# Expert loop over sets of four, six ring places, and 256-column gate and up products folded by a matrix

### What is the reference?

```python
def hierarchical_moe(h, w_group, b_group, w_expert, b_expert, w_gate, w_up, w_down):
    ...
    _, grp = lax.top_k(g_logits, 1)
    ...
    top_v, top_i = lax.top_k(e_in, TOP_K_IN_GROUP)
    gates = p_grp[:, None] * jax.nn.softmax(top_v, axis=-1)
    ...
    def expert_block(args):
        xb, e = args
        return (jax.nn.silu(xb @ w_gate[e]) * (xb @ w_up[e])) @ w_down[e]
    ...
    out = jnp.zeros((N + 1, D_), F32).at[row_tok].add(ys.astype(F32) * row_gate[:, None])[:N]
```

### What does the change do?

- The gate and up products have 256 moving columns in place of 128. Chunks of even and odd number go to different row groups of the result, so that each holds a part; ScalarE (gate) and VectorE (up) copy the parts to SBUF, and a product with the matrix `fold` adds the two parts and turns the result over at once. Silu and the product act on the turned form.
- TensorE's loop body is one set of four experts. xT[0] is the one place that the products read; the next set is gathered into xT[1] and copied. spread and pick_gated have one buffer each.
- After the first eight experts the ring has six places, `LOOP_AT`, each with a semaphore of its own.

```diff
+SET_LOADS = 3 * SET
+LOOP_AT = (8, 7, 0, 1, 2, 3)
+LOOP_RING = len(LOOP_AT)
...
+        fold=np.kron(np.eye(2), np.tile(np.eye(SLOTS), (2, 1))),
...
@@ sync @@
+            def load_set(first_expert, experts_before):
+                for n in range(SET_LOADS):
+                    if n < LOOP_RING:
+                        wait_used(SET_LOADS - LOOP_RING + n, experts_before - SET)
                     else:
-                        wait_used(n - RING, experts_before)
-                    load(n, first_expert)
+                        wait_used(n - LOOP_RING, experts_before)
+                    load_loop(n, first_expert)
...
-            with sp.Fori(2, EXPERTS // RING) as turn:
-                load_turn(turn * RING, turn * RING)
+            with sp.Fori(RING // SET + 1, EXPERTS // SET) as s:
+                load_set(s * SET, s * SET)
...
@@ tensor @@
+            def fold_parts(part, to):
+                for c in range(2):
+                    last = mm(to[:, 2 * P + c * 2 * SLOTS:2 * P + (c + 1) * 2 * SLOTS], part[:, c * P:(c + 1) * P],
+                              const("fold"), start=True, stop=True)
+                return last
...
                         for k in range(CHUNKS):
-                            for j in range(FQ):
-                                last = mm(bank[2 + u % 2][SLOTS * j:SLOTS * (j + 1), what * P:(what + 1) * P],
-                                          xT[:, b, k, SLOTS * e:SLOTS * (e + 1)],
-                                          ring[:, piece_of(n, first_turn), k * FF + j * P:k * FF + (j + 1) * P],
-                                          start=(k == 0), stop=(k == CHUNKS - 1))
+                            if what == e == 0 and k % 4 == 0 and not (first_turn and done == 0):
+                                pe.wait_ge(xT_moved, sets * 2 + (k // 4 - 1))
+                            for h in range(2):
+                                row = SLOTS * (2 * h + k % 2)
+                                last = mm(bank[2 + what][row:row + SLOTS, 0:2 * P],
+                                          xT[:, 0, k, SLOTS * e:SLOTS * (e + 1)],
+                                          ring[:, piece_at(n), k * FF + h * 2 * P:k * FF + (h + 1) * 2 * P],
+                                          start=(k < 2), stop=(k >= CHUNKS - 2))
...
-                    pe.wait_ge(hidden_done, done + 1)
-                    tr(bank[4][:, 0:P], hidden, ident).then_inc(hiddenT_psum, 1)
-                    if e == 1:
+                    pe.wait_ge(gate_copied, done + 1)
+                    fold_parts(gate_part, bank[2]).then_inc(gateT_psum, 1)
+                    if e == SET - 1:
...
+                    pe.wait_ge(up_copied, done + 1)
+                    fold_parts(up_part, bank[3]).then_inc(upT_psum, 1)
...
-            expert_pass(0, True)
-            with pe.Fori(1, passes) as it:
-                expert_pass(it, False)
+            for s in range(RING // SET):
+                set_pass(s, True)
+            with pe.Fori(RING // SET, passes * 2) as s:
+                set_pass(s, False)
...
@@ scalar @@
-                    act.wait_ge(up_psum, done + 1)
-                    fn(hidden_gate, bank[2 + u % 2][:, 0:P], ACT.Silu).then_inc(silu_done, 1)
-                    act.wait_ge(hiddenT_psum, done + 1)
-                    fn(hiddenT, bank[4][:, 0:P], ACT.Copy).then_inc(hiddenT_done, 1)
+                    act.wait_ge(gate_psum, done + 1)
+                    fn(gate_part, bank[2][:, 0:2 * P], ACT.Copy).then_inc(gate_copied, 1)
+                    act.wait_ge(gateT_psum, done + 1)
+                    fn(hidden_gate, bank[2][:, 2 * P:3 * P], ACT.Silu).then_inc(silu_done, 1)
...
@@ vector @@
+                    dve.wait_ge(up_psum, done + 1)
+                    ve.tensor_copy(up_part, bank[3][:, 0:2 * P]).then_inc(up_copied, 1)
                     dve.wait_ge(silu_done, done + 1)
-                    ve.tensor_tensor(hidden, hidden_gate, bank[2 + u % 2][:, P:2 * P], ALU.mult
+                    dve.wait_ge(upT_psum, done + 1)
+                    ve.tensor_tensor(hiddenT, hidden_gate, bank[3][:, 2 * P:3 * P], ALU.mult
                                      ).then_inc(hidden_done, 1)
...
-                    store_xT(e, 1 - b)
+                    store_xT(e)
+                    if e == SET - 1:
+                        dve.wait_ge(xT_done, done + (SET + 1))
+                        for half in range(2):
+                            chunks = slice(4 * half, 4 * half + 4)
+                            ve.tensor_copy(xT[:, 0, chunks, :], xT[:, 1, chunks, :]).then_inc(xT_moved, 1)
```

More of the change, by code:

```diff
@@ L59 @@
                bias=GROUPS + EXPERTS, first8=GROUPS, first64=EXPERTS, slot=SLOTS, round_start=MAX_ROUNDS, earlier=P // 2,
-               logmult=SEQ, router=CHUNKS * P)
+               logmult=SEQ, fold=2 * SLOTS, router=CHUNKS * P)
 COLS, _at = {}, 0
@@ L197, in trunk @@
         x2T = smalls[:, scratch_at:scratch_at + D].rearrange("p (c s) -> p c s", c=CHUNKS)
+        gate_part = smalls[:, scratch_at:scratch_at + 2 * P]
+        up_part = smalls[:, scratch_at + 2 * P:scratch_at + 4 * P]
         N_PROB = 6
@@ L208, in trunk @@
         pick = region_k.rearrange("p (b t s) -> p b t s", b=16, t=TILES)[:, 8:10]
-        pick_gated = region_k.rearrange("p (b t s) -> p b t s", b=16, t=TILES)[:, 10:12]
-        spread = region_k.rearrange("p (b t s) -> p b t s", b=16, t=TILES)[:, 12:14]
+        pick_gated = region_k.rearrange("p (b t s) -> p b t s", b=16, t=TILES)[:, 10]
+        spread = region_k.rearrange("p (b t s) -> p b t s", b=16, t=TILES)[:, 12]
         hidden_gate = region_k[:, 14 * 512:14 * 512 + P]
-        hidden = region_k[:, 14 * 512 + P:14 * 512 + 2 * P]
         hiddenT = region_k[:, 14 * 512 + 2 * P:14 * 512 + 3 * P]
@@ L302, in trunk @@
         ring_in = [sem(f"ring_in{s}") for s in range(RING)]
+        loop_in = [sem(f"loop_in{s}") for s in range(LOOP_RING)]
         tables_ready = sem("tables_ready")
@@ L357, in trunk @@
         xT_done = sem("xT_done")
+        xT_moved = sem("xT_moved")
         gate_psum = sem("gate_psum")
@@ L361, in trunk @@
         hidden_done = sem("hidden_done")
-        hiddenT_psum = sem("hiddenT_psum")
-        hiddenT_done = sem("hiddenT_done")
+        gate_copied = sem("gate_copied")
+        up_copied = sem("up_copied")
+        gateT_psum = sem("gateT_psum")
+        upT_psum = sem("upT_psum")
         spread_psum = sem("spread_psum")
@@ L498, in wait_used, with load_loop @@
                 sp.wait_ge((gate_psum, up_psum, down_psum)[what], experts_before + (e + 1))
[L500 to L504, removed]
-                    else:
-                        wait_used(n - RING, experts_before)
-                    load(n, first_expert)
+            def load_loop(n, first_expert):
+                sp.dma_start(ring[:, LOOP_AT[n % LOOP_RING], :], source(n, first_expert + matrix_of(n)[0])
+                             ).then_inc(loop_in[n % LOOP_RING], 16)
+            def load_set(first_expert, experts_before):
+                for n in range(SET_LOADS):
+                    if n < LOOP_RING:
+                        wait_used(SET_LOADS - LOOP_RING + n, experts_before - SET)
+                    else:
+                        wait_used(n - LOOP_RING, experts_before)
+                    load_loop(n, first_expert)
             sp.wait_ge(score_done, 2 * GROUP_UNITS)
@@ L528, in _ @@
                 load(n, 0, first_turn=True)
-            for n in range(LOADS):
-                if n < RING:
-                    wait_used(last_held(n), 0)
-                else:
-                    wait_used(n - RING, RING)
-                load(n, RING)
-            with sp.Fori(2, EXPERTS // RING) as turn:
-                load_turn(turn * RING, turn * RING)
+            for n in range(SET_LOADS):
+                if n < LOOP_RING:
+                    wait_used(last_held(LOOP_AT[n]), 0)
+                else:
+                    wait_used(n - LOOP_RING, RING)
+                load_loop(n, RING)
+            with sp.Fori(RING // SET + 1, EXPERTS // SET) as s:
+                load_set(s * SET, s * SET)
             sp.wait_ge(routing_done, 1)
@@ L541, in _ @@
                 with sp.Fori(1, rounds) as r:
-                    with sp.Fori(0, EXPERTS // RING) as turn:
-                        load_turn(turn * RING, r * EXPERTS + turn * RING)
+                    with sp.Fori(0, EXPERTS // SET) as s:
+                        load_set(s * SET, r * EXPERTS + s * SET)
             for t in range(TILES):
@@ L811, in combine @@
             def combine(t, half, b, to):
-                return mm(bank[to][:, :], spread[:, b, t, :], y_rows[:, b, half * 512:(half + 1) * 512],
+                return mm(bank[to][:, :], spread[:, t, :], y_rows[:, b, half * 512:(half + 1) * 512],
                           start=True, stop=True).then_inc(combine_psum, 1)
@@ L817, in _, with set_pass, piece_at @@
             pe.wait_ge(first_half_in, 3 * 16)
[L819 to L825, removed]
```

(76 more changed lines are left out.)

### What does the profiler show before the change?

The page is one execution under the profiler, slowest core; times in us unless marked ns, Lnnn a source line. Parts: engine busy times, 40 slices in busy tenths (PEclk is TensorE's granted clock), DMA queues, the critical chain, the costliest instruction groups (busy, mean ns, idle before and its releaser), DMA issues.

```text
span 1235.1 us, 30106 instructions
## 1 busy us (share of the span) xinstructions
PE 985.8 (80%) x13378; PEld 710.8 (58%) x13378; DVE 371.7 (30%) x870; ACT 260.4 (21%) x630; POOL 93.9 (8%) x95
## 2 busy tenths in 40 slices
PE   8999999998997667677677777777777587668777
PEld 7777777776665545454454554554555455445454
DVE  5666446446222212121212121221222121212123
ACT  7445554454111101110111101111101110111010
POOL 0001443441000000000000000000000000000000
PEclk9999999998999998999989999998998998979898
DMA  8212124508999999999999999999999999999983
GB/s 305 103 69 68 70 77 196 205 13 322 427 426 426 427 426 426 426 426 426 427 426 425 426 428 425 425 426 428 425 426 426 427 425 426 426 427 425 425 379 157
DMA packets 36101, 428.82 MB, mean 347 GB/s; under 512 B 3968, under 2 KB 4096, under 8 KB 11008
## 3 DMA queue, kind: packets, MB, share of 16 engines
q1 hardware_dynamic: 35968, 426.73, 82.4%
HBM read 424.62 MB, written 2.10 MB: 345 GB/s over the span
## 4 chain that ended last, share of the span: by engine, by line
PE 46%; DMA 44%; issue 4%; DVE 3%; ACT 3%; SPq 0%; DVEq 0%
DMA ring<-w_down 41%; PE bank L853 8%; PE bank L874 6%; PE bank L812 6%; PE bank L807 6%; PE bank L560 4%; PE bank L562 4%; PE bank L561 4%; DMA ring<-w_up 2%; PE bank L639 1%; PE bank L652 1%; PE bank L668 1%; PE bank L715 1%; PE bank L777 1%; DVE slot_lo L1097 1%
## 5 line engine op out<-in xcount | busy, mean ns | idle before, releaser
L853 PE MATMUL bank<-ring,regions 128*32 128x128 f32 x8192 | 252.2, 277 | 67.5 <-DMA ring<-w_up 61.5
L853 PEld LDWEIGHTS bank<-ring,regions 128*32 128x32 f32 x8192 | 220.5, 111 | 134.3 <-DMA ring<-w_up 72.5
L874 PE MATMUL bank<-ring,regions 128*32 128x256 f32 x2048 | 163.4, 465 | 90.0 <-DMA ring<-w_down 70.5
L874 PEld LDWEIGHTS bank<-ring,regions 128*32 128x32 f32 x2048 | 80.0, 128 | 146.6 <-issue 101.5
L812 PE MATMUL bank<-regions 128*128 128x512 f32 x272 | 137.0, 630 | 28.3 <-issue 28.3
L807 PEld LDWEIGHTS bank<-regions 128*128 128x128 f32 x1024 | 129.3, 205 | 35.0 <-issue 35.0
L807 PE MATMUL bank<-regions 128*128 128x128 f32 x1024 | 141.5, 295 | 0.0
L1372 DVE COPY regions<-bank 32x256 f32<-32x256 f32 x128 | 54.3, 424 | 289.1 <-PE bank L874 288.3
L1070 ACT ACTIVATE regions<-bank 128x128 f32<-128x128 f32 x64 | 17.7, 277 | 540.9 <-PE bank L853 540.9
L1354 DVE TENSOR_TENSOR regions<-regions,bank 128x512 f32<-128x512 f32 x136 | 93.3, 687 | 70.5 <-PE bank L812 68.8
L1368 DVE TENSOR_TENSOR regions<-regions,bank 128x128 f32<-128x128 f32 x64 | 18.4, 287 | 290.8 <-ACT regions L1070 290.8
(11 more groups left out here) (147 smaller groups left out, 828.1 us busy)
## 6 DMA issues: line engine op xcount, KB each, us to landing
ring<-w_gate SPq DMA_DIRECT2D x64, 2048.0 KB, 37.1
ring<-w_up SPq DMA_DIRECT2D x63, 2048.0 KB, 36.6
ring<-w_down SPq DMA_DIRECT2D x62, 2048.0 KB, 35.3
ring<-w_pairs SPq DMA_DIRECT2D x24, 512.0 KB, 4.2
ring<-w_down SPq DMA_DIRECT2D x4, 1024.0 KB, 7.2
ring<-x_turned SPq DMA_DIRECT2D x8, 256.0 KB, 6.9
ring<-w_pairs SPq DMA_DIRECT2D x8, 256.0 KB, 7.0
regions<-x SPq DMA_DIRECT2D x4, 512.0 KB, 11.0
```

The lines of the kernel that those rows point to most:

```text
L853: last = mm(bank[2 + u % 2][SLOTS * j:SLOTS * (j + 1), what * P:(what + 1) * P], xT[:, b, k, SLOTS * e:SLOTS * (e + 1)], ring[:, piece_of( ...
L874: last = mm(bank[6][SLOTS * q:SLOTS * (q + 1), 0:256], hiddenT[:, SLOTS * j:SLOTS * (j + 1)], ring[:, piece_of(n_down, first_turn), j * D ...
```

### How long did it take before?

| what | value |
|---|---|
| median of 3 runs (lowest to highest) | 1236.61 us (1235.6 to 1238.57) |
| the profiled execution, its own time | 1237.22 us |
| its span | 1235.1 us |
| TensorE matmul busy | 985.8 us, 80% |
| TensorE weight load busy | 710.8 us, 58% |
| VectorE busy | 371.7 us, 30% |
| ScalarE busy | 260.4 us, 21% |
| HBM read | 424.62 MB |
| instructions | 30106 |

### What was expected?

The prediction took the DMA stream of expert weights to bound the kernel from about 300 to 1200 us. Less code and the added copies summed as 1236.6 - 2.1 + 0.3 = 1234.8 us, range 1231 to 1239.

### Faster or slower?

Change in run time: -1.5%.

| | us |
|---|---|
| before, median of 4 | 1236.11 (1233.68 to 1238.57) |
| changed, median of 4 | 1217.74 (1214.05 to 1218.31) |
| ratio, 95% interval | 0.9845 (0.9825 to 0.9866) |
| the profiled execution after: its time, its span | 1218.31, 1216.5 |

The account below looks back on a forecast made before the run.

Parts of the forecast that it names:

- The stream of weights bounds the kernel, and the compute engines only use slack: From about 300 to 1200 us: DMA engines 0.99 to 1.01 busy, an expert's TensorE chain near 10.7 us against 14.8 us of DMA.
- 28% fewer TensorE records, so 28% less code to fetch: Per expert about 116 of some 420 TensorE records go; 0.28 x 0.8% x 920 us = 2.1 us less.
- up to 4.8 us of TensorE's time for each added loop turn: A second loop turn per eight experts: up to 4.8 us of issue, claimed to fit in TensorE's slack.
- The instruction queue takes 0.8% of the engines' time, over 920 us: Code fetches' share of DMA engine time, the base of the 2.1 us saving.
- The two added VectorE copies cost 0.3 us at the end: At the end, copies stand ahead of the last additions, which end 0.7 us after the combines; most hides, +0.3 us.
- Six ring places may be too few, and the DMA queue runs nearly dry, 1245 us: Strongest way to slower: TensorE stalls at doubled loop turns, 14 turns lose 0.5 to 1 us each; slower had chance 0.15.

### Why was the prediction wrong?

The forecast was 1234.8 us (1231 to 1239), no clear change; measured were 1217.74 us.

**The main cause.** TensorE's loop body of eight experts was fetched anew at every turn, by the DMA engines that the weights keep saturated; the body of four experts is not fetched again (58 instruction packets in 600:1100 before, none after). Lengthening only the loop of the changed kernel back to eight experts gave 1229.72 us, with 90 instruction packets in the whole execution instead of 26. So the length of the loop alone is worth 12.0 of the 18.4 us, (1229.72 - 1217.74) / (90 - 26) = 0.19 us per packet.

The other 6 us no run isolates. Between the changed kernel with the long loop and the kernel before (1235.17 us on the same chip) lie 5.5 us and 31 packets, as 256-column products make the body shorter. In the profiled executions 1.6 us of it are the granted clock at the very end; what is left is 0.13 us per packet. Issuing each 256-column product as two of 128 columns within the short loop changed nothing (1217.64 us), so it is not the products by themselves. No run shortened the loop of the kernel before and nothing else.

**"The stream of weights bounds the kernel, and the compute engines only use slack": right.** The DMA engines are 1.01 busy before and after. Idle products of 6.9 us on TensorE at each loop turn cost nothing (1217.74 us), and 128-column products in place of 256-column ones cost nothing either. What this step left out is that the code comes over the same DMA engines.

**"28% fewer TensorE records, so 28% less code to fetch": the first step that failed.** The fetch was reckoned in proportion to the instructions carried out. It depends on whether one turn of the loop stays in TensorE's instruction memory: 79% of the packets went, and in 600:1100 all of them, 58 before and none after. (The share itself was miscounted: the pages have 57 matmul and 57 weight-load records fewer per expert, of some 360 in the rows of the loop and not 420, 32%; that changes the term by 0.3 us.) The forecast also allowed up to 4.8 us of TensorE's time for each added loop turn; the changed kernel shows no wait at its turns at all (0.0 us ahead of the combines, with which a turn begins).

The size of a turn can be estimated from rows. Before, 58 packets in 500 us are about 14 in the 119 us that eight experts take, some 225 KB. With the loop of the changed kernel at eight experts 43 packets came in 500 us, about 10 a turn, 165 KB, so its four-expert body is about 83 KB. The whole executions agree: with the long loop TensorE goes through 16 bodies of four experts (two ahead of the loop, seven turns of two), with the short one it fetches three (two ahead and the loop's own). If each is fetched whole, 13 more bodies are 64 more packets, 4.9 packets or 81 KB each, the size found from the middle. So the whole body is fetched at each turn.

With 128-column products in the short loop 32 packets came in place of 26, for three bodies, so two packets, about 32 KB, are added to each, in all about 115 KB, and it is still not fetched again. So the limit lies between about 115 and 165 KB. The Trainium skill, "Runtime: NRT & Kernel Launch", section "Instruction fetch mechanics", gives TensorE 128 KiB of instruction memory, refilled in blocks of 16 KiB; 128 KiB lies between these two estimates, and the packets are of 16 KiB. By the same section of the Trainium skill the cost of crossing such a block is mostly hidden; here, with the DMA engines 1.01 busy, it was 0.19 us of kernel time per block, and the measurement decides.

**"The instruction queue takes 0.8% of the engines' time, over 920 us": the second step that failed.** All of it would have been 7.4 us by that reckoning, and 17.0 us were gained up to the last down product. The 0.8% is a mean over 16 engines, and a load has landed only when its last packet is through. With code fetched in the loop the stream ended with 20 us at half rate (DMA share 0.51 from 1199 to 1216 us), without it in 3 us: half of the engines carried the backlog. The rates tell the same: 1.08% fewer weights over 16 engines are about 2.2% on eight, and 2.2% of 890 us are 19 us of backlog. Told as two parts, 9.6 us from the higher rate of weights and about 10 us from the drain, less about 1.5 us for the drain that is left, make 18 us, against the 17.0 us of the chain. So the time lost fits the load of the slowest engines and not the mean.

The lengthened loop brought packets and half-rate drain (11 us) back together, so the fetches cause the backlog; that they fall on just those eight engines is in no row and is inferred. Their own time explains only a part of the size: 58 packets were 0.8% x 16 x 500 us = 64 us of engine time, 1.1 us each, and the 95 packets fewer, spread over eight engines, are 13 us apiece, not 17. The cause of the rest stays open.

**"The two added VectorE copies cost 0.3 us at the end": missed.** They hid wholly: the last eight combines take 6.88 us and the last addition 0.69 us in both kernels. Instead the last down product and gather took 1.6 us less (1.93 and 1.98 us against 2.67 and 2.86 us). The granted clock (of 2.4 GHz) was 1.00 over these two after, and 0.69 before, between its two levels of 1.2 and 2.4 GHz; 5.5 us x 0.69 = 3.8 us is close to the 3.9 us that they take at 1.00. In the 13 us ahead of them TensorE had been busy for 8.8 us before and 10.8 us after. No run isolated why the clock differs; the forecast had no term for it, and as far as it is owed to the clock this part of the gain is luck.

**"Six ring places may be too few, and the DMA queue runs nearly dry, 1245 us": not so.** Six places in the loop of the kernel before gave 1236.84 us, ratio to it 1.0006 (0.9995 to 1.0018), and in the changed kernel a load still lands 27 us after its issue, with the DMA share at 1.01.

### What carries over to other kernels?

Where DMA is saturated, look at the line of the instruction queue over a stretch in the loop: a loop body that fits the engine's instruction memory makes it vanish (here about 115 KB did), one that doesn't is fetched whole at each turn (here about 165 KB was). Count the code of one turn, not the instructions carried out. Each 16 KB packet of code cost 0.19 us of kernel time here, more than the 0.07 us that its 1.1 us come to as a mean over 16 engines; that it loads only some of them is the likely reason. A stream that ends in a long stretch at half rate says that its engines are unevenly loaded, which the mean busy share in the middle cannot show.

### What did the runs show of the hardware?

- A loop body of about 83 KB, and one of about 115 KB (estimates from packets and records), is not fetched again by TensorE; one of about 165 KB, and one of about 225 KB, is, whole, at each turn.
- TensorE stood still for up to 5.2 us at a turn that had to be fetched while the DMA engines were busy (28.3 us in six turns before, 28.7 us in six with the longer loop put back); that wait fits in slack here, as 6.9 us of idle products at each of 14 turns cost no time.
- With code fetched in the loop the stream of weights ends with half of the 16 DMA engines still busy (share 0.51 from 1199 to 1216 us before). This lasts 20 us with eight ring places and about 13 us with six, and with six the stream is slower in the middle instead (422 GB/s against 426). That the backlog grows over the whole loop is inferred from this.
- The same down product and gather took 5.5 us at a granted clock of 0.69 and 3.9 us at 1.00.
